# A mixture-of-experts kernel: the down product moved ahead of five of the eight sums, indices read earlier, router by tile

## The edit

In groups 1 to 11 the down product stands after three of the eight sums and ahead of the other five; ScalarE's copies into `ye` then wait for all eight sums, which read the old `ye`, and its first group is taken out of the loop for that. The expert numbers of group 2 are read into SyncE's registers ahead of the third quarter piece of group 1 instead of after the fourth. The router's matmuls wait for each tile of `xt2` instead of for pairs, and take both parts of a tile together. In the choice of experts, two comparisons, a product and a sum on VectorE become a difference and two fused operations.

```diff
--- before.py
+++ after.py
@@ -350,6 +350,7 @@
         SIZES = (2, 2, 4, *[2] * 8, 4, 4)
         GROUPS = len(SIZES)
         LAST = GROUPS - 1
+        DOWN_FIRST = range(1, LAST)
         FIRST_RANK = (0, 2, 24, *range(4, 4 + WIDE, 2), 20, 28)
         USES = [(0, 0), (0, 1), (1, 0), (0, 2), (1, 1), (1, 2), *((i, part) for i in range(2, GROUPS) for part in range(3))]
         FIRST_LOAD = {use: sum(SIZES[i] for i, _ in USES[:at_]) for at_, use in enumerate(USES)}
@@ -577,12 +578,15 @@
 
                 Q = HOME // 4
                 for product, n, quarter in (("half_gate", 1, 0), ("half_gate", 2, 1), ("half_gate", 3, 2), ("sp_gate", 1, 3)):
+                    if quarter == 2:
+                        sp.wait_ge(S["ranks"], 1)
+                        experts = [expert_at(FIRST_RANK[2] + s) for s in range(SIZES[2])]
                     sp.wait_ge(S[product], n)
                     for s in range(2):
                         load_piece(1, 2, s, 2 + s, quarter * Q, quarter * Q + Q)
-                sp.wait_ge(S["ranks"], 1)
                 for i in range(2, GROUPS):
-                    experts = [expert_at(FIRST_RANK[i] + s) for s in range(SIZES[i])]
+                    if i > 2:
+                        experts = [expert_at(FIRST_RANK[i] + s) for s in range(SIZES[i])]
                     if i == 2:
                         for part, product, n, first, lo, hi in (
                                 (0, "half_gate", 4, 0, 0, Q), (0, "half_gate", 5, 0, Q, 2 * Q), (0, "sp_up", 1, 0, 2 * Q, HOME),
@@ -1120,9 +1124,9 @@
 
             def route(pair):
 
-                pe.wait_ge(S["xt2"], 2 * pair + 2)
-                for part in range(2):
-                    for k in (2 * pair, 2 * pair + 1):
+                for k in (2 * pair, 2 * pair + 1):
+                    pe.wait_ge(S["xt2"], k + 1)
+                    for part in range(2):
                         rows_ = halves[k % 2][1]
                         moving = xt2[:, k, 0:2 * P] if part == 0 else over(xt2[:, k, 2 * P:M], 4)
                         last = mm(bank[5][rows_, 2 * P * part:2 * P + P * part], par[:, lo_r + 36 * k:lo_r + 36 * k + C], moving,
@@ -1344,7 +1348,8 @@
                     for k in range(4):
                         last = pe.transpose(bank[1][:, k * P:k * P + P], hid_s[:, k * P:k * P + P], K("ident"))
                     last.then_inc(S["hid_tr"], 1)
-                    for j in range(KD if i else 0):
+                    ahead = 0 if i == 0 else 3 if i in DOWN_FIRST else KD
+                    for j in range(ahead):
                         if j == 3:
                             pe.wait_ge(S["hidT"], i + 1)
                         combine(i, COMB, j)
@@ -1353,6 +1358,8 @@
                     pe.wait_ge(S["xe"], 4 * i + 8)
                     for half in range(2):
                         down_product(i, half).then_inc(S["sp_dn"], 1)
+                    for j in range(ahead, KD if i else 0):
+                        combine(i, COMB, j)
 
                 def keep_warm(n, b):
 
@@ -1691,20 +1698,23 @@
                         act.wait_ge(S["sp_gather"], 4 * i + q + 1)
                         A(xe[:, 2 * q:2 * q + 2, :], bk(2 + q, 2, P), ACT.Copy).then_inc(S["xe"], 1)
 
-                def group(i):
+                def group(i, waits_for_sums=False):
                     act.wait_ge(S["sp_gate"], i + 1)
                     A(silu_s, bank[0][:, :], ACT.Silu).then_inc(S["sp_silu"], 1)
                     take(i + 1)
                     act.wait_ge(S["hid_tr"], i + 2 * NC + 1)
                     A(hidT, bk(1, 4, P), ACT.Copy).then_inc(S["hidT"], 1)
+                    if waits_for_sums:
+                        act.wait_ge(S["sp_comb"], KD * i)
                     for half in range(2):
                         act.wait_ge(S["sp_dn"], 2 * i + half + 1)
                         A(ye[:, half * 512:half * 512 + 512], bank[4 + half][:, :], ACT.Copy).then_inc(S["sp_ye"], 1)
 
                 take(0)
                 nc.scalar.preload_act_table(ACT.Silu)
-                with act.Fori(0, GROUPS - 1) as i:
-                    group(i)
+                group(0)
+                with act.Fori(1, GROUPS - 1) as i:
+                    group(i, True)
                 keep_norm()
                 act.wait_ge(S["sp_gate"], GROUPS)
                 A(silu_s, bank[0][:, :], ACT.Silu).then_inc(S["sp_silu"], 1)
@@ -2254,10 +2264,9 @@
             step(V.tensor_reduce(ev, rte.rearrange("p m g e -> p m e g"), AX.X, ALU.add))
             mine, other = spread(ev, EG), ev.unsqueeze(2).to_broadcast([P, 3, EG, EG])
             earlier = K("earlier").rearrange("p (e f) -> p e f", e=EG)
-            TT(above, other, mine, ALU.is_gt)
-            step(TT(level, other, mine, ALU.is_equal))
-            step(TT(level, level, over(earlier, 3), ALU.mult))
-            step(TT(above, above, level, ALU.add))
+            step(TT(above, other, mine, ALU.subtract))
+            step(STT(level, above, 0.0, over(earlier, 3), ALU.is_equal, ALU.mult))
+            step(STT(above, above, 0.0, level, ALU.is_gt, ALU.add))
             step(V.tensor_reduce(oh1, above, AX.X, ALU.add))
             step(TS(oh2, oh1, 1.5, None, ALU.is_lt))
             TT(taken.rearrange("p m (g e) -> p m g e", g=G), spread(ohg, EG), oh2.unsqueeze(2).to_broadcast([P, 3, G, EG]), ALU.mult)\
```

## The program it belongs to

```python
def hier_moe(x, p):
    ...
    gprob = jax.nn.softmax((xt @ p['router_g'] + p['router_g_b']).astype(f32), axis=-1)
    gp, gidx = lax.top_k(gprob, 1)
    elog = (xt @ p['router_e'] + p['router_e_b']).astype(f32).reshape(-1, N_GROUPS, EXPERTS_PER_GROUP)
    elog = jnp.take_along_axis(elog, gidx[:, :, None], axis=1)[:, 0]
    ev, eidx = lax.top_k(elog, TOP_K_IN_GROUP)
    wts = gp * jax.nn.softmax(ev, axis=-1)
    ...
    def expert(acc, inp):
        wg, wu, wd, ge = inp
        h = jax.nn.silu(xt @ wg) * (xt @ wu)
        return acc + ge[:, None] * (h @ wd).astype(f32), None
```

## The kernel as it stood

| | |
|---|---|
| time, median of 3 | 840.9 us (840.29 to 845.02) |
| profiled execution, its own time | 841.79 us |
| its span in the profile | 840.0 us |
| TensorE busy | 792.4 us (94%) |
| VectorE, ScalarE busy | 405.4 us (48%), 170.0 us (20%) |
| moved by DMA | 248.09 MB, mean 295 GB/s |
| chain that ended last | PE 74%, DMA 14%, DVE 7% |

### Profiler output for the unedited kernel

The page is one execution under the profiler, slowest core; times in us unless marked ns, Lnnn a source line. Parts: engine busy times, 40 slices in busy tenths (PEclk is TensorE's granted clock), DMA queues, the critical chain, the costliest instruction groups (busy, mean ns, idle before and its releaser), DMA issues.

```text
span 840.0 us, 13401 instructions
## 1 busy us (share of the span) xinstructions
PE 792.4 (94%) x5458; PEld 476.8 (57%) x5458; DVE 405.4 (48%) x1021; ACT 170.0 (20%) x329; POOL 30.6 (4%) x89
## 2 busy tenths in 40 slices
PE   9999999999999999999999989999999999758985
PEld 7657777787567767767453534553554455214552
DVE  6377899764549776327643404412431441304303
ACT  3342011336321331004120101110111111001103
POOL 0000301600010000000000000000000000000000
PEclk9999999999999999999999999999999999879999
DMA  7323254233433505997999999999999999999994
GB/s 297 101 79 107 75 169 147 80 135 110 166 121 101 182 27 214 423 424 265 383 416 379 428 427 430 424 428 429 426 426 428 429 427 425 429 428 426 420 411 174
DMA packets 33135, 248.09 MB, mean 295 GB/s; under 512 B 3728, under 2 KB 5008, under 8 KB 19888
## 3 DMA queue, kind: packets, MB, share of 16 engines
q1 hardware_dynamic: 32928, 246.68, 73.1%
q10 hardware_dynamic: 144, 0.52, 0.2%
HBM read 242.27 MB, written 4.92 MB: 294 GB/s over the span
## 4 chain that ended last, share of the span: by engine, by line
PE 74%; DMA 14%; DVE 7%; SPq 2%; issue 2%; ACT 1%; DVEq 0%
PE psum L1266 27%; PE psum L669 13%; DMA sb_spare<-w_gu 7%; PE psum L680 5%; DMA sb_arena<-w_gu 5%; PE psum L1202 5%; PE psum L1146 4%; PE psum L1325 4%; SPq L614 2%; DMA sb_constant<-w_dn 2%; PE psum L1117 2%; DVE sb_arena L1933 1%; DVE sb_arena L1930 1%; PE psum L993 1%; PE psum L1193 1%
## 5 line engine op out<-in xcount | busy, mean ns | idle before, releaser
L1266 PE MATMUL psum<-sb_arena 128*64 128x512 f32 (+1 forms) x1184 | 274.1, 613 | 27.3 <-DMA sb_arena<-w_gu 13.0
L1266 PEld LDWEIGHTS psum<-sb_arena 128*64 128x64 f32 (+1 forms) x1184 | 82.7, 129 | 196.2 <-issue 165.1
L669 PE MATMUL psum<-sb_arena 128*128 128x313 f32 (+2 forms) x480 | 127.4, 424 | 0.4 <-DMA sb_arena<-w_in 0.4
L2410 DVE TENSOR_TENSOR sb_arena<-sb_arena,psum 128x512 f32<-128x512 f32 x13 | 8.9, 687 | 214.0 <-PE psum L1266 214.0
L669 PEld LDWEIGHTS psum<-sb_arena 128*128 128x128 f32 x480 | 90.1, 190 | 35.2 <-issue 2.3
L2394 DVE TENSOR_TENSOR sb_arena<-sb_arena,psum 128x288 f32<-128x288 f32 x96 | 42.8, 454 | 59.4 <-PE psum L1325 57.1
L680 PE MATMUL psum<-sb_arena 128*128 128x288 f32 x256 | 69.2, 421 | 0.0
L1266 PE MATMUL psum<-sb_spare,sb_arena 128*64 128x512 f32 (+1 forms) x144 | 66.7, 618 | 0.0
L1266 PE MATMUL psum<-sb_constant,sb_arena 128*64 128x512 f32 (+1 forms) x144 | 66.4, 615 | 0.0
L680 PEld LDWEIGHTS psum<-sb_arena 128*128 128x128 f32 x256 | 47.6, 193 | 18.1 <-issue 5.7
L2403 DVE STREAM_TRANSPOSE sb_arena<-sb_arena 32x64 f32<-32x64 f32 (+1 forms) x208 | 50.9, 245 | 2.7
(11 more groups left out here) (435 smaller groups left out, 882.5 us busy)
## 6 DMA issues: line engine op xcount, KB each, us to landing
sb_arena<-w_gu SPq DMA_DIRECT2D x40, 2048.0 KB, 32.0
sb_arena<-w_dn SPq DMA_DIRECT2D x20, 2048.0 KB, 32.6
sb_arena<-w_gu SPq DMA_DIRECT2D x17, 1024.0 KB, 14.5
sb_arena<-w_in SPq DMA_DIRECT2D x30, 512.0 KB, 3.5
sb_constant<-w_gu SPq DMA_DIRECT2D x6, 2048.0 KB, 34.4
sb_spare<-w_gu SPq DMA_DIRECT2D x6, 2048.0 KB, 35.8
sb_arena<-w_dn SPq DMA_DIRECT2D x20, 512.0 KB, 13.3
sb_arena<-w_gab SPq DMA_DIRECT2D x16, 512.0 KB, 3.6
```

The costliest lines, as they stand in the source:

```text
L669: last = mm(bk(n % 2, N)[:, first_col(n):], w_ring[n % 2][:, k, :], (xw if n < 2 else xnT)[:, k, first_col(n):], start=(k == 0), stop=(k = ...
L1266: last = mm(bank[b][own_, :], rows[:, k, own_], weights(s, k), start=(k == 0), stop=(k == of - 1))
```

## Measured

The edit hardly moved the run time (+0.33%).

Over 20 runs of each the changed kernel takes 844.36 us (median), the kernel before 841.64 us: ratio 1.0033, 95% interval 1.0022 to 1.0043. It became slower by 2.7 us. The profiled execution after took 845.98 us with a span of 844.2 us, 4.2 us more than the span before; it is one of the longer ones, so times read from the two traces lie somewhat further apart than the medians. A ratio is estimated from the runs and need not be the quotient of the two medians.

The account below looks back on a forecast made before the run. The prediction took DMA loading as the bound, the last load setting the end. At gate product 2, +0.6 - 0.3 = +0.3 us; later groups' some 6 us were taken in by a load wait: 841.1 us, range 838.6 to 843.0.

Parts of the forecast that it names:

- the hole in the loading at 447 us: DMA engines run dry until group 1's down halves free their homes, some 1.6 us lost; forecast to close, reappearing later.
- 0.3 was said: At gate product 2, whose end releases the next loads: +0.6 us uncovered last add, -0.3 us router, sum +0.3 us.
- the two holes together: Loading gaps at 447 us (some 1.6 us) and before 460 us (some 0.5 us); the first's loss moves into the second.
- the rival named for faster: About 838 us if the second hole does not grow and the router gives its full share; faster by over 0.5%: 0.09.
- the router gives TensorE about 0.3 us: Ahead of the expert products: shorter VectorE work and the router by tile together take 0.3 us off before gate product 2.
- Its split: Router gain: perhaps 0.2 us from one VectorE operation less (0.36 us), about 0.1 us from the router by tile.
- each steady group pays about 0.6 us: Gate product waits for VectorE's last add, no longer covered by a down product: 0.47 us, with hand-over some 0.6 us.
- takes this lateness in: TensorE, some 6 us late over the later groups, waits for a load issued at 707.27 landing 40.57 us later, absorbing it.
- ten later groups: Groups after group 2, each +0.6 us, making TensorE some 6 us late, all taken in by a load wait.
- the price of a late last sum: In each group the gate product waits for one VectorE add, 0.47 us, with the hand-over some 0.6 us.
- The rival named for slower: If the load queue does not cover TensorE's lateness, the whole 6 us show, at 847 us; slower by over 0.5%: 0.06.
- the end hangs on the last load: DMA engines move some 427 GB/s from about 465 to about 829 us, and the last load sets the end.

## Looking back

### Why the prediction was wrong

No change was forecast, 841.1 us with a range up to 843.0; measured were 844.36 us against 841.64 us, slower by 0.33% (0.22% to 0.43%). The forecast counted from 840.9 us, the median of three runs; 0.7 us of the distance between 841.1 and 844.36 us is that start, the other 2.6 us are the missed loss.

The main cause: in group 11, the last but one, the five sums (products on TensorE that spread the result of the group before over the tokens) moved behind the down product push VectorE's 16 transposes (4.12 us) behind them, and there the very next work of TensorE, the sums of the last group, reads what the transposes write. TensorE idles 4.67 us instead of 0.77, its granted clock falls to 0.50, the sums of the last group take 6.60 instead of 4.12 us, and the last gate product starts at 794.72 instead of 787.06 us, 7.7 us late. Behind it the kernel before had 0.73 + 2.55 + 0.48 = 3.8 us of waits for loads; they take in half. The other half, 3.6 us, arrives at the last quarter of the down product (831.75 instead of 828.11 us) and makes the end late. (These are times of the two profiled executions; over all runs the loss is 2.7 us.) With group 11 alone put back in the old order the kernel took 841.69 us, no different from the kernel before (ratio 0.9982 to 1.0008); with the new order in group 11 alone it took 844.52 us and idled the same 4.67 us (ratio 1.0002 to 1.0035). That within group 11 it is the transposes that hold up TensorE is read from the trace; no run moved them alone.

Point by point:

- That the hole in the loading at 447 us closes and opens again, as the next loads hang on the gate product of group 2, was right. Those loads went at 458.33 instead of 457.79 us, later by 0.54 us where 0.3 was said, and the two holes together grew from 2.1 to 2.7 us. The term that the sum lacked is the splitting of the sums: in two runs they take TensorE 4.31 instead of 4.05 us, which with the wait of 0.64 us and the router's -0.35 us makes the 0.55 us. So the rival named for faster, a second hole that does not grow (838 us), did not come about either.
- That the router gives TensorE about 0.3 us was right as a sum: the first expert product starts at 390.65 instead of 391.00 us. Its split (0.2 us from VectorE, 0.1 us from the router by tile) was not: 0.08 of the 0.35 us are there ahead of the router's last products (the work before them starts at 373.07 instead of 373.15 us) and are the same behind them (379.10 instead of 379.18 us), so the router by tile gives nothing that can be seen; the shorter choice of experts gives the other 0.27 us.
- That each steady group pays about 0.6 us, because the last add is no longer covered, was right for the wait (0.64 us), but the group became 1.05 us longer. The other 0.4 us are not waits: 0.26 us of them are the sums, which now come in two runs instead of one with products of another shape between them, and some 0.14 us lie in the gate and up products. Why these take longer was not isolated.
- That the wait for the load ahead of group 11's products takes this lateness in was right: TensorE comes to the down product of group 10 at 720.54 instead of 715.25 us, 5.3 us late, and to the gate product of group 11 2.6 us late (730.89 instead of 728.31 us, where it had waited 5.97 us for a load). Ahead of the up product of group 11 it waits 9.73 us for a load in both kernels and starts it at 747.70 us after and 747.89 before.
- The step that failed was to count group 11 among the "ten later groups" whose delay that wait takes in. Its sums stand behind the wait. Before the change they ran in front of the down product, where TensorE waited for the load of the down product anyway (2.23 us idle before, 4.65 after); the change took five of them out of free time and put them on the path. And as the price of a late last sum only the add was counted (0.47 us), not what VectorE does behind the adds. In groups 1 to 10 the gate and up products cover those 4.1 us; between group 11 and the last group's sums there are no such products.
- The rival named for slower, TensorE's lateness of all groups showing at the end at 847 us, was not what happened; groups 1 to 10 with the new order and group 11 with the old one cost nothing that can be measured.
- That the end hangs on the last load was right for the kernel before, where the last quarter of the down product waits for it (0.48 us), and stopped being right. (The 427 GB/s that the prediction gives up to 829 us hold to 780 us; from 780 to 800 us the rate is 417 and from 800 to 820 us 411 GB/s.) In the trace after, TensorE waits for no load behind 767 us. Behind the last gate product it also runs 38 products of ones (fillers that keep it busy, their result unused; two records each in the profile); 22 of them, some 5.2 us, taken out of the changed kernel bring it to 840.63 us (ratio 0.9981 to 1.0005), and the last quarter waits for its load again, at 826.75 us. Taken out of the kernel before they change nothing in the time (0.9988 to 1.0018), though there the granted clock fell to 0.53 and slower products used up half of what was taken out.

TensorE's busy time did not show the loss: 792.4 us before, 796.1 after, 94% of the span in both. The Trainium skill, "Trainium Kernel Development and Optimization", section Performance Expectations, calls matmul busy time a bad metric for how close a kernel is to roofline, because matmuls are pipelined. No run here shows that reason; what the trace shows is another one: the same eight sums, at half the clock, count 2.5 us more as busy time, of 3.7 us added in all.

### What to carry to other kernels

When work is moved behind a long product in a loop, follow not only that work but what the next engine does behind it (here 4.1 us of transposes), and ask for the last turns of the loop one by one what still covers it; the steady group tells nothing of them. A wait for a load takes in only the delays that arise in front of it, so work that stood in front of such a wait was free and is not behind it. Filler products that keep a clock up are free only as long as their engine waits for something else: count them as work as soon as it does not.

### What the runs showed of the hardware that was not expected

- A wait of 4.67 us cost TensorE another 2.5 us: the eight sums after it (16 records) took 6.60 instead of 4.12 us, at a granted clock of 0.50 until 788 us. With filler products in the wait the clock stayed at 1.00 and the same sums took 2.18 + 2.21 us, with 0.47 us of waiting for VectorE between, so 1.7 of the 2.5 us came back; the kernel's time showed no gain that can be resolved (844.45 us).
- In the kernel before with fewer filler products, 16 products (32 records) ran 6.52 instead of 3.65 us after a wait of 5.21 us, and the kernel took the same time (841.33 against 841.71 us): behind the slow products TensorE no longer waits for a load.
- Eight sums (16 records) that take 4.05 us in one run take 1.62 + 2.69 = 4.31 us in runs of three and five.
